# A hybrid S5 / forgetting-attention decoder step on 8 cores: where four small pieces of work stand

## The chip, the cores and the metric

The program runs on all 8 cores of one Trainium2 chip. Each core works alone on its own slice of the tokens: there is no collective. The metric is the device time in microseconds of the slowest core, and the time of a kernel is the median of several executions. A profile is one further execution, recorded on its slowest core (core 1 here).

Engines are named as in the profile: PE is TensorE (PEld its weight load), DVE is VectorE, ACT is ScalarE, POOL is GpSimd, SP is SyncE, which here only issues DMAs.

## The reference, cut to what matters

One layer of a decoder, in float32, on 512 prompt tokens and 8 sequences of 4 new tokens with 2048 cached positions each:

```python
z = rms_norm(x, norm_g) @ w_in
u, q, k, v, f_logit, gate_ssm, gate_att = split(z)      # q, k are normed once more per head
logf = log_sigmoid(f_logit + b_f)
# S5 branch: a diagonal complex state per group, scanned over the tokens
h[t] = a_bar * h[t-1] + b_bar @ u[t]
y = gelu(real(c @ h) + d * u);  y_ssm = y * sigmoid(y @ w_glu + b_glu)
# attention with forget gates: a prompt form and a form over the paged cache
k_past = cache_k[page_table];  v_past = cache_v[page_table]          # 16 pages of 128 rows per sequence
p = softmax(concat([q @ k_past * scale + decay, q @ k * scale + ...])) ;  y_att = p @ concat([v_past, v])
merged = sigmoid(gate_ssm) * (y_ssm @ w_br_ssm) + sigmoid(gate_att) * (y_att @ w_br_att)
x = x + merged @ w_out
xn = rms_norm(x, norm_ffn_g)
x = x + (silu(xn @ w_ffn_gate) * (xn @ w_ffn_up)) @ w_ffn_down
```

`rms_norm` multiplies every token by 1/sqrt(mean(x*x) + eps): one number for each of the 516 tokens that a core holds.

## The kernel before, in words

**Tiling.** A core owns 68 tokens (64 of the prompt, and the 4 new ones of one sequence) but computes u, k and v for a window of 516 tokens, which ends at its own. Every weight matrix is cut into units of 128 x 1024 floats (512 KB). For each unit SP issues a load into a buffer `w_raw`, ACT copies it rounded into `w_hi` (L426), DVE writes the rest `w_raw - w_hi` over it as `w_lo` (L434), and PE makes three products of it (high by high, high by low, low by high).

**Stages.** PE takes the units in one written order. First 48 window steps (`win`, m = 0 to 47, the products of L458, about 6 us each), two for each 128 columns of u, k and v; into them are set the 16 units of q (behind steps in `Q_STEPS`) and 24 of the 64 gate units (behind m = 39 to 46). Then 40 gate steps (k = 0 to 39, L444 to L448), which also carry the prompt attention (`PAIR_STEP`, `PAIR_EACH`: four pairs of heads), the scores of the cached keys (`DEC_STEP`: page p behind step `DEC_STEP + 2p`) and the sums of y (from `Y_STEP` = 30). Then w_glu (8 units, during which the decode probabilities are turned and the first V pages used), both branch matrices, w_out, the gate and up matrices and the down matrix of the FFN.

**Order.** Nothing is scheduled by a tool: each engine runs its own instruction stream in the written order and waits on semaphores. So an instruction that waits holds all behind it on its engine. The loads have 4 to 10 `w_raw` buffers (`RAW_SLOTS`), and a load is issued when the unit before it in its buffer is used up. The ring of 10 begins behind the last window step (unit `U_REST`); four of its buffers and the first K page buffers lie where the window's x was, and are free only when the window is finished (`s_used` at `U_REST`) and ACT has copied the core's own columns (`s_xo`).

**The token roots.** PE sums the squares of the tokens by matmuls of `ones` (L1145). In the middle of window step 2 `spread_sums` (L1203 to L1221) spreads the sums over all partitions with the matrix `spread` (L1210) and also makes a form with the tokens on the partitions (L1216). ACT takes square roots of both (`roots`, L900 to L913), DVE inverts them with one Newton step (`inverse`, L1648 to L1653): `rstd` is 128 x 516, `f_root` 128 x 5. The first window tile can leave PSUM only with `rstd` (L1731), and PE's step m = 4 waits for that tile (L1228).

**GpSimd.** POOL spreads u for the product with B (`uz`, L741 to L746), then runs the state recurrence, three instructions for each of the 4 decode and 64 prompt positions (`next_state`, L765 to L770), then negates `c_t`, stores k and the states, and only then issues the indirect gathers of the pages (`gather`, L809 to L814): a ring of four buffers for K, six for V.

**Softmax of the decode rows.** DVE takes the maximum behind k = 38 (`NEW_STEP`), ACT exponentiates 128 x 2048 scores at the first step of w_glu (L1037), and PE turns them behind the third (L1464, L1468).

Of the kernel before, what the change touches and what calls it, by code (L numbers as in the profile page):

```python
# [53 lines left out]
Q_STEPS, G_STEPS = (33, 34, 35, 36, 37), tuple(range(39, 47))  # L54
# [4 lines left out]
def unit_order():  # L59

    order, q, g = [], 0, 0
    for m in range(N_WIN * UW):
        order.append(("win", m))
        if m in Q_STEPS:
            n = 2 * UD - q if m == Q_LAST else SMALL
            order += [("q", q + k) for k in range(n)]
            q += n
        if m in G_STEPS:
            order += [("gate", g + k) for k in range(SMALL)]
            g += SMALL  # L70
# [48 lines left out]
DEC_STEP = 5  # L119
# [52 lines left out]
def build(nc, a):  # L172
# [108 lines left out]
    newton = in_v("newton", [P, 2, T])  # L281
# [18 lines left out]
    spread = in_w("spread", [P, P])  # L300
# [250 lines left out]
    s_ones = sem("ones_ready")  # L551
    s_ssum, s_ssev = sem("tile_squares_summed"), sem("square_sums_copied")
# [52 lines left out]
    with nc.Block() as block:  # L605
# [57 lines left out]
        def _(pool):  # L663
# [77 lines left out]
            step(pool, pool.memset(uz[:, :, :, :], 0.0))  # L741
            for j in range(4):
                r = slice(32 * j, 32 * j + 32)
                step.also(pool.tensor_copy(uz[r, :, j, :], u_own[r, :, :]))
            step.settle(pool)
            pool.sem_inc(s_uz, 1)  # L746
# [48 lines left out]
            step.also(pool.tensor_copy(coef[:, 0, 0, :], a_bar[:, 0, :]))  # L795
# [12 lines left out]

# [7 lines left out]

            step.also(pool.tensor_copy(st_own[:, :, :, 0], hs[:, :, :, OWN_P - 1]))
# [18 lines left out]
        def _(act):  # L836
# [23 lines left out]
            hi_to(act, u_win(1))  # L860
            window_hi(3)
            squares(1)
# [36 lines left out]
            def roots():  # L899
# [24 lines left out]
            for m in range(N_WIN * UW):  # L924
# [3 lines left out]
                hi_to(act, ahead[u_win(m)])  # L928
                for kind, n, u in small_behind(m):
# [56 lines left out]
            for k in range(N_GATES * UD - G_EARLY):  # L986
# [40 lines left out]
            for n in range(N_GLU * UH):  # L1027
# [7 lines left out]
                if n == 0:  # L1035
                    act.wait_ge(s_dmax, 1)
                    act.activation(scores[:, :], scores[:, :], ACT.Exp, bias=dec_stat[:, 1:2],  # L1037
                                   accum_out=dec_sum[:, 0:1])
# [1110 lines left out]
```

## Time and profile before

| | |
|---|---|
| median of 3 runs | 1095.49 us (1093.96 to 1096.0) |
| the profiled execution, its own time | 1100.29 us |
| its span on the slowest core | 1098.1 us (the cores: 1089.4 to 1098.1) |
| PE busy | 1023.7 us, 93% |
| DVE busy | 781.4 us, 71% |
| ACT busy | 606.6 us, 55% |
| POOL busy | 314.3 us, 29% |
| HBM read | 268.40 MB |
| mean TensorE clock granted, core 1 | 0.984 |

How to read it: busy is the time in which an engine ran an instruction; matmuls are pipelined, so a PE that is busy need not be at its peak. The page cuts the span into 40 slices of 27.45 us. The chain of waits follows the work that ended last back to what released it at each step. A wait row gives the engine and tile that waited, the engine and tile that it waited for, the time in total, how often, and the longest.

### The profile page before, as it was taken

What the parts mean: (1) busy time and instruction counts of PE and PEld (TensorE: products, weight loads), DVE (VectorE), ACT (ScalarE), POOL (GpSimd) and SP (SyncE); (2) the same over time, 40 slices, a digit from 0 to 9 for tenths busy, and PEclk for the clock granted to TensorE, in tenths of its full rate; (3) what the DMA queues carried; (4) which work ended last, traced back from release to release, by engine and by line L of the source; (5) the groups of instructions that cost most, each with busy time, mean ns of one, the idle gap of its engine ahead of it and who ended that gap; (6) DMA issues with size and microseconds to landing.
All of it is one profiled execution on the core that took longest, in us unless ns stands there. A gap on an engine that the chain in (4) does not pass through costs nothing.

```text
span 1098.1 us, 15987 instructions; the slowest of 8 cores (1089.4 to 1098.1 us)
## 1 busy us (share of the span) xinstructions
PE 1023.7 (93%) x6196; PEld 693.9 (63%) x6196; DVE 781.4 (71%) x993; ACT 606.6 (55%) x737; POOL 314.3 (29%) x513
## 2 busy tenths in 40 slices
PE   5899999999989998799888998999999999999998
PEld 4799999999868885445554554544544444444443
DVE  5977778655765547376665987887877778777776
ACT  5513343323443436355764777776766666666665
POOL 2684440465998888221140000000000000000000
PEclk9989999999999999799899999999999999999999
DMA  8412140323764559999999999999999999999996
GB/s 271 155 61 78 59 134 22 88 78 110 219 194 155 185 203 276 260 314 292 302 294 325 319 325 334 323 331 325 330 331 322 335 320 338 324 324 334 323 334 215
DMA packets 75451, 270.63 MB, mean 246 GB/s; under 512 B 10140, under 2 KB 10308, under 8 KB 74540
## 3 DMA queue, kind: packets, MB, share of 16 engines
q1 hardware_dynamic: 68976, 251.12, 70.6%
q0 software_dynamic: 5248, 18.22, 5.7%
q8 instruction: 49, 0.80, 0.3%
q10 hardware_dynamic: 1152, 0.28, 0.1%
q14 instruction: 26, 0.21, 0.1%
HBM read 268.40 MB, written 1.18 MB: 245 GB/s over the span
## 4 chain that ended last, share of the span: by engine, by line
PE 37%; DMA 31%; POOL 14%; DVE 9%; ACT 5%; issue 4%; SPq 0%; POOLq 0%; ACTq 0%; DVEq 0%
DMA w_raw<-w_up 17%; PE ps L458 15%; DMA w_raw<-w_down 8%; PE ps L448 6%; DVE w_lo L434 6%; POOL h_prod L767 5%; PE ps L444 5%; PE ps L445 4%; POOL h_t L769 4%; POOL hs L770 4%; ACT w_hi L426 3%; DMA x_raw<-x_t 2%; DMA page<-cache_v,idx 2%; PE ps L1175 1%; DMA w_raw<-w_out 1%
## 5 line engine op out<-in xcount | busy, mean ns | idle before, releaser
L434 DVE TENSOR_TENSOR w_lo<-w_raw,w_hi 128x1024 fp32r<-128x1024 f32 x464 | 570.6, 1237 | 274.4 <-ACT w_hi L426 268.4
L426 ACT ACTIVATE w_hi<-w_raw 128x1024 fp32r<-128x1024 f32 x464 | 489.3, 1059 | 442.2 <-PE ps L458 133.5
L458 PE MATMUL ps<-xn_hi,w_hi 128*128 128x258 f32 x768 | 163.4, 295 | 2.9 <-DVE stage L1731 2.9
L458 PE MATMUL ps<-xn_lo,w_hi 128*128 128x258 f32 x768 | 158.3, 288 | 0.0
L444 PE MATMUL ps<-w_hi,x_hi 128*68 128x512 f32 x352 | 140.5, 399 | 5.0 <-ACT w_hi L426 4.4
L445 PE MATMUL ps<-w_hi,x_lo 128*68 128x512 f32 x352 | 138.4, 393 | 0.0
L458 PEld LDWEIGHTS ps<-xn_hi,w_hi 128*128 128x128 f32 x768 | 123.5, 195 | 6.7 <-DVE stage L1731 3.1
L458 PEld LDWEIGHTS ps<-xn_lo,w_hi 128*128 128x128 f32 x768 | 122.4, 195 | 0.2
L448 PE MATMUL ps<-w_lo,x_hi 128*68 128x512 f32 x352 | 115.9, 410 | 6.4 <-DVE w_lo L434 1.4
L458 PE MATMUL ps<-xn_hi,w_lo 128*128 128x258 f32 x768 | 100.9, 284 | 0.0
L458 PEld LDWEIGHTS ps<-xn_hi,w_lo 128*128 128x128 f32 x768 | 96.4, 190 | 0.4 <-issue 0.4
L448 PEld LDWEIGHTS ps<-w_lo,x_hi 128*68 128x68 f32 x352 | 39.6, 138 | 67.5 <-DVE w_lo L434 58.2
L444 PEld LDWEIGHTS ps<-w_hi,x_hi 128*68 128x68 f32 x352 | 48.5, 138 | 51.1 <-ACT w_hi L426 19.1
L444 PE MATMUL ps<-w_hi,h_hi 128*68 128x512 f32 x176 | 70.3, 399 | 1.1 <-ACT w_hi L426 1.0
L445 PE MATMUL ps<-w_hi,h_lo 128*68 128x512 f32 x176 | 69.2, 393 | 0.0
L445 PEld LDWEIGHTS ps<-w_hi,x_lo 128*68 128x68 f32 x352 | 48.6, 138 | 26.4
L448 PE MATMUL ps<-w_lo,h_hi 128*68 128x512 f32 x176 | 58.4, 413 | 3.0
L767 POOL TENSOR_TENSOR h_prod<-hs,coef 128x128 f32<-128x128 f32 x66 | 50.2, 761 | 5.2
L769 POOL TENSOR_TENSOR h_t<-h_prod 128x64 f32<-128x64 f32 x68 | 43.5, 640 | 5.3
L448 PEld LDWEIGHTS ps<-w_lo,h_hi 128*68 128x68 f32 x176 | 18.9, 138 | 35.5 <-DVE w_lo L434 32.4
L770 POOL TENSOR_TENSOR hs<-h_t,hs 128x64 f32<-128x64 f32 x68 | 38.8, 570 | 5.3
L444 PEld LDWEIGHTS ps<-w_hi,h_hi 128*68 128x68 f32 x176 | 24.2, 138 | 25.4 <-ACT w_hi L426 9.1
(392 smaller groups left out, 1273.2 us busy)
## 6 DMA issues: line engine op xcount, KB each, us to landing
w_raw<-w_up SPq DMA_DIRECT2D x176, 512.0 KB, 12.7
w_raw<-w_down SPq DMA_DIRECT2D x88, 512.0 KB, 12.8
w_raw<-w_gate SPq DMA_DIRECT2D x64, 512.0 KB, 6.2
w_raw<-w_kvu SPq DMA_DIRECT2D x48, 512.0 KB, 5.2
w_raw<-w_out SPq DMA_DIRECT2D x32, 512.0 KB, 8.4
w_raw<-w_q SPq DMA_DIRECT2D x16, 512.0 KB, 5.0
w_raw<-w_br_ssm SPq DMA_DIRECT2D x16, 512.0 KB, 8.6
w_raw<-w_br_att SPq DMA_DIRECT2D x16, 512.0 KB, 6.4
```

The source lines that it names most:

```text
L426: act.activation(w_hi[hi_slot[n]][:, :], w_raw[s][:, :], ACT.Copy).then_inc(s_hi, 1)
L434: eng.tensor_tensor(w_lo[s][:, :], w_raw[s][:, :], w_hi[hi_slot[n]][:, :].bitcast(F32), ALU.subtract)\
L444: pe.matmul(out, hi(KU * j + kt), whi[:, cols], start=j == 0 and kt == 0, stop=False)
L445: pe.matmul(out, lo(KU * j + kt), whi[:, cols], start=False, stop=False)
L448: mm = pe.matmul(out, hi(KU * j + kt), wlo[:, kt * NT:(kt + 1) * NT], start=False, stop=j == units - 1 and kt == KU - 1)
L458: mm = pe.matmul(ps[:, bank + half, 0:HT], w[:, kt * P:(kt + 1) * P], x[:, s * KW + kt, half * HT:(half + 1) * HT], start=first, stop=last ...
L767: step(pool, pool.tensor_tensor(h_prod[:, :, :, :], x.unsqueeze(1).broadcast_to([P, 2, 2, STILES]), coef[:, :, :, :], ALU.mult))
L769: step(pool, pool.tensor_tensor(h_t[:, :, :], h_prod[:, :, 0, :], h_prod[:, :, 1, :], ALU.add))
L770: step(pool, pool.tensor_tensor(hs[:, :, :, t], h_t[:, :, :], hs[:, :, :, t], ALU.add))
L1175: mm = pe.matmul(ps[:, 5, m * 16 * BLOCKS:(m + 1) * 16 * BLOCKS], pw_nat[:, w % 2, s, g, :, :].rearrange("p c n -> p (c n)"), u_nat[:, w / ...
```

## The change

Four pieces of work move, and one of them changes its form:

1. **Token roots.** The 516 sums are no longer spread over the partitions. The root and its inverse are made on `f_root` alone (tokens on partitions), and behind window step 2 five matmuls with a broadcast column of `f_root` against the identity spread the finished inverses; ACT copies them into `rstd`. The squares of the first two groups come earlier on PE and ACT.
2. **q** stands behind four window steps (four units each) instead of five.
3. **GpSimd.** The first four K gathers are issued before the last four of the 64 positions, `DEC_STEP` goes from 5 to 7, and the copies of u into `uz` go from POOL to ACT.
4. **Places by one or two units.** The decode exponentials stand in ACT's last gate step; the turn of the prompt probabilities, the sums behind it and the first turn of the glu stand one unit later.

```diff
-Q_STEPS, G_STEPS = (33, 34, 35, 36, 37), tuple(range(39, 47))
+Q_STEPS, G_STEPS = (33, 34, 35, 36), tuple(range(39, 47))
-            n = 2 * UD - q if m == Q_LAST else SMALL
+            n = 2 * UD // len(Q_STEPS)
-DEC_STEP = 5
+DEC_STEP = 7
...
@@ gpsimd
-            step(pool, pool.memset(uz[:, :, :, :], 0.0))
-            for j in range(4):
-                r = slice(32 * j, 32 * j + 32)
-                step.also(pool.tensor_copy(uz[r, :, j, :], u_own[r, :, :]))
-            step.settle(pool)
-            pool.sem_inc(s_uz, 1)
+            pool.memset(uz[:, :, :, :], 0.0).then_inc(s_uz, 1)
...
             for x, t in [(h_run[:, :, :], 0)] + [(hs[:, :, :, t - 1], t) for t in range(1, OWN_P)]:
+                if t == OWN_P - 4:
+
+                    pool.wait_ge(s_used, U_REST)
+                    pool.wait_ge(s_xo, 2)
+                    for i in range(K_RING):
+                        gather(i)
                 next_state(x, t)
...
-            pool.wait_ge(s_used, U_REST)
-            pool.wait_ge(s_xo, 2)
-            for i in range(N_PAGES + K_RING):
+            for i in range(K_RING, N_PAGES + K_RING):
                 gather(i)
@@ scalar
             hi_to(act, u_win(1))
+            squares(1)
             window_hi(3)
-            squares(1)
...
-                act.activation(two(rstd[:, :]), pair(3), ACT.Sqrt, scale=1.0 / D_MODEL, bias=eps)
-                act.activation(two(newton[:, 0, :]), pair(3), ACT.Identity, scale=1.0 / D_MODEL, bias=eps)\
-                   .then_inc(s_root, 1)
...
+                if m == 2:
+
+                    act.wait_ge(s_rturn, 1)
+                    act.activation(rstd[:, 0:SEQ], ps[:, 6, :], ACT.Copy)
+                    act.activation(rstd[:, SEQ:T], ps[:, 7, 0:DEC_SEQ], ACT.Copy).then_inc(s_rspr, 1)
...
+                if m == BU_STEP - 1:
+
+                    act.wait_ge(s_uz, 1)
+                    for j in range(4):
+                        r = slice(32 * j, 32 * j + 32)
+                        act.activation(uz[r, :, j, :], u_own[r, :, :], ACT.Copy).then_inc(s_uz, 1)
...
+                if k == NEW_STEP + 1:
+                    act.wait_ge(s_dmax, 1)
+                    act.activation(scores[:, :], scores[:, :], ACT.Exp, bias=dec_stat[:, 1:2],
+                                   accum_out=dec_sum[:, 0:1])
...
@@ tensor
-                pe.wait_ge(s_wfg, 2)
-                for half in range(2):
-                    pe.matmul(ps[:, 6 + half, 0:HT], spread[:, :], ss_pad[:, half * HT:(half + 1) * HT],
-                              start=True, stop=True)
...
+                if m == 2:
+
+                    pe.wait_ge(s_rtok, 1)
+                    pe.wait_ge(s_tab, 48)
+                    for b in range(5):
+                        at_b = (6, b * P) if b < 4 else (7, 0)
+                        cols = min(P, T - b * P)
+                        mm = pe.matmul(ps[:, at_b[0], at_b[1]:at_b[1] + cols], f_root[:, 0, b:b + 1].broadcast_to([P, P]),
+                                       ident[:, 0:cols], start=True, stop=True)
+                    mm.then_inc(s_rturn, 1)
...
-                if at_k == 4 and 0 <= pr < 4:
+                if at_k == 5 and 0 <= pr < 4:
                     prompt_turn(pr)
-                if at_k == 6 and 0 <= pr < 4:
+                if at_k == 7 and 0 <= pr < 4:
                     prompt_values(pr)
...
-                if n == UH:
+                if n == UH + 1:
                     glu_turn(0)
@@ vector
             magnitude()
+            eng.wait_ge(s_root, 2)
+            inverse(f_root[:, 0, :], f_root[:, 1, :], f_root[:, 2, :])
+            eng.sem_inc(s_rtok, 1)
             lo_to(eng, first_ahead)
...
-                if m == 1:
-                    eng.wait_ge(s_root, 2)
-                    inverse(rstd[:, :], newton[:, 0, :], newton[:, 1, :])
                 lo_to(eng, ahead[u_win(m)])
                 if m == 1:
+                    eng.wait_ge(s_rspr, 1)
                     inverse(r_own[:, 0:1], r_own[:, 1:2], r_own[:, 2:3])
```

On DVE, before the first window tile leaves PSUM (`stage<-ps,rstd`), the order before is, from the last units of the setup on:

```order
L434 TENSOR_TENSOR w_lo_190<-w_raw_176,w_hi_204 128x1024
L434 TENSOR_TENSOR w_lo_191<-w_raw_177,w_hi_201 128x1024
L1650 RECIPROCAL rstd<-rstd 128x516
L1651 SCALAR_TENSOR_TENSOR newton<-rstd 128x516
L1579 TENSOR_TENSOR newton<-newton 128x516
L1653 SCALAR_TENSOR_TENSOR rstd<-newton,rstd 128x516
L434 TENSOR_TENSOR w_lo_192<-w_raw_178,w_hi_202 128x1024
L1650 RECIPROCAL r_own<-r_own 68x1
```

and in the changed kernel it is, at the same place (the numbers behind the names only tell buffers apart):

```order
L1660 RECIPROCAL f_root<-f_root 128x5
L1661 SCALAR_TENSOR_TENSOR f_root<-f_root 128x5
L1589 TENSOR_TENSOR f_root<-f_root 128x5
L1663 SCALAR_TENSOR_TENSOR f_root<-f_root 128x5
L432 TENSOR_TENSOR w_lo_188<-w_raw_174,w_hi_202 128x1024
L432 TENSOR_TENSOR w_lo_189<-w_raw_175,w_hi_199 128x1024
L432 TENSOR_TENSOR w_lo_190<-w_raw_176,w_hi_200 128x1024
L1660 RECIPROCAL r_own<-r_own 68x1
```

The four instructions of 516 columns are gone, and the four of 5 columns, which stood behind the first tile, stand ahead of three units.

On POOL, at the end of the recurrence (`h_prod`, `h_t`, `hs` are one position), the order before is:

```order
L767 TENSOR_TENSOR h_prod<-hs,coef 128x128
L769 TENSOR_TENSOR h_t<-h_prod 128x64
L770 TENSOR_TENSOR hs<-h_t,hs 128x64
L805 TENSOR_SCALAR c_t<-c_t 128x32x32
L807 DMA k_out<-k_t 1024x1x68
L817 COPY st_own<-hs 128x64
L818 COPY st_own<-hs 128x64
L820 DMA st_out<-st_own 128x128
L813 DMA page_134<-cache_k,idx 128x1024
```

and in the changed kernel, from four positions before the end (eleven more instructions of these positions stand where the dots are):

```order
L793 DMA page_132<-cache_k,idx 128x1024
L793 DMA page_133<-cache_k,idx 128x1024
L793 DMA page_135<-cache_k,idx 128x1024
L793 DMA page_136<-cache_k,idx 128x1024
...
L764 TENSOR_TENSOR hs<-h_t,hs 128x64
L813 TENSOR_SCALAR c_t<-c_t 128x32x32
L815 DMA k_out<-k_t 1024x1x68
L817 COPY st_own<-hs 128x64
L818 COPY st_own<-hs 128x64
L820 DMA st_out<-st_own 128x128
L793 DMA page_132<-cache_k,idx 128x1024
```

The first four gathers stand ahead of twelve instructions of the recurrence and of the two stores; the fifth, which needs the first page used, still stands behind all of them.

## Rows read from the trace of the kernel before

**Rows 1.** The page: GB/s in the 40 slices of the span.

```profile
GB/s 271 155 61 78 59 134 22 88 78 110 219 194 155 185 203 276 260 314 292 302 294 325 319 325 334 323 331 325 330 331 322 335 320 338 324 324 334 323 334 215
```

**Rows 2.** Stretches: bounds, length, busy PE PEld DVE ACT POOL, granted clock, DMA share, GB/s.

```profile
420.00:450.00 30.00, 16.64 (x86) 9.10 (x85) 16.23 (x17) 12.10 (x13) 19.11 (x21) 0.77 0.99 258
450.00:600.00 150.00, 132.87 (x1139) 76.31 (x1137) 93.45 (x115) 88.61 (x106) 30.54 (x28) 0.97 0.96 303
600.00:700.00 100.00, 96.11 (x427) 55.01 (x426) 86.90 (x94) 74.26 (x85) 0.00 (x0) 1.00 1.00 324
700.00:1090.00 390.00, 376.89 (x1504) 184.99 (x1502) 308.62 (x268) 266.41 (x265) 0.00 (x0) 1.00 0.99 327
```

**Rows 3.** Waits of PE: total us, times, longest.

```profile
PE ps L1361 <- DMA page<-cache_k,idx: 12.8, 1, 12.8
...
PE ps L1254 <- DVEq L1754: 4.6, 1, 4.6
PE ps L1464 <- ACT new_sc L1039: 4.2, 1, 4.2
PE ps L1335 <- DVE prob L1870: 3.8, 2, 2.6
PE ps L458 <- DVE stage L1731: 2.9, 1, 2.9
```

**Rows 4.** Short stretches behind PE's waits, and one at full clock.

```profile
54.56:60.60 6.04, 6.04 (x28) 6.04 (x29) 5.32 (x23) 0.00 (x0) 5.18 (x17) 0.51 0.04 12
60.60:66.60 6.00, 6.00 (x52) 6.00 (x51) 5.41 (x18) 1.06 (x1) 5.29 (x18) 1.00 0.28 87
329.57:333.60 4.03, 4.03 (x24) 4.03 (x25) 1.82 (x2) 0.87 (x2) 3.48 (x8) 0.58 0.00 0
447.36:453.00 5.64, 5.64 (x27) 3.21 (x28) 0.61 (x1) 1.06 (x1) 0.94 (x1) 0.50 1.02 283
```

**Rows 5.** PE from window step 2 to step 4: start, length, instruction, [idle before].

```profile
38.45 1.14 PE L1210 MATMUL ps<-ss_pad,spread 128*128 128x258 f32 x4
...
54.56 0.80 PE L458 MATMUL ps<-xn_hi,w_hi 128*128 128x258 f32 x2 [2.91 <-DVE stage L1731]
```

**Rows 6.** DVE in order of time, up to the first window tile.

```profile
37.29 0.18 DVE L1629 TENSOR_SCALAR disc<-disc 128x32 f32<-128x32 f32 x1
...
46.05 3.36 DVE L1650 RECIPROCAL rstd<-rstd 128x516 f32<-128x516 f32 x1
...
51.72 1.22 DVE L434 TENSOR_TENSOR w_lo<-w_raw,w_hi 128x1024 fp32r<-128x1024 f32 x1
...
53.82 0.69 DVE L1731 TENSOR_TENSOR stage<-ps,rstd 128x516 f32<-128x516 f32 x1
```

**Rows 7.** DVE at the norm of q.

```profile
328.09 1.36 DVE L1579 TENSOR_TENSOR q_nat<-q_nat,q_stat 68x1024 f32<-68x1024 f32 x1
```

**Rows 8.** POOL at the end of the recurrence, in order of time.

```profile
419.08 0.52 POOL L767 TENSOR_TENSOR h_prod<-hs,coef 128x128 f32<-128x128 f32 x1
...
429.37 2.77 POOL L805 TENSOR_SCALAR c_t<-c_t 128x1024 f32<-128x1024 f32 x1 [0.20 <-POOL hs L770]
...
436.17 1.04 POOL L813 DMA_INDIRECT page<-cache_k,idx  x1 [0.27 <-issue]
...
448.75 0.94 POOL L813 DMA_INDIRECT page<-cache_k,idx  x1 [7.89 <-PE ps L1361]
```

**Rows 9.** PE: window's end, and scores of pages 0, 1 and 5.

```profile
420.47 0.60 PE L1201 MATMUL ps<-ident,stage 128*128 128x128 f32 x4
...
447.36 1.08 PE L1361 MATMUL ps<-page,qz 128*32 128x128 f32 x16 [12.80 <-DMA page<-cache_k,idx]
...
453.40 0.64 PE L1361 MATMUL ps<-page,qz 128*32 128x128 f32 x16
...
472.95 0.64 PE L1361 MATMUL ps<-page,qz 128*32 128x128 f32 x16
```

**Rows 10.** ACT ahead of the decode exponentials.

```profile
538.95 1.05 ACT L426 ACTIVATE w_hi<-w_raw 128x1024 fp32r<-128x1024 f32 x1
```

More of the change, by code:

```diff
@@ L280, in build @@
     in_v = Area(o_v, o_v1)
-    newton = in_v("newton", [P, 2, T])
     disc = in_v("disc", [P, 14, STILES])
@@ L299, in build @@
     ss_pad = in_w("ss_pad", [P, T])
-    spread = in_w("spread", [P, P])
     b_t = at("b_t", [P, KH, 2, P], F32, o_u)
@@ L551, in build @@
     s_ones = sem("ones_ready")
+    s_rtok, s_rturn, s_rspr = sem("tokens_rstd_ready"), sem("rstd_spread"), sem("rstd_ready")
     s_ssum, s_ssev = sem("tile_squares_summed"), sem("square_sums_copied")
@@ L794, in _, with gather @@
             pool.wait_ge(s_const, 80)
+            def gather(i):
+                if page_before[i] is not None:
+                    pool.wait_ge(s_pgu, page_before[i] + 1)
+                pool.indirect_dma_start(page[page_slot[i]][:, :], None, a["cache_k" if i < N_PAGES else "cache_v"],
+                                        bass.IndirectOffsetOnAxis(ap=idx[:, i % N_PAGES:i % N_PAGES + 1], axis=0))\
+                    .then_inc(s_page[page_slot[i]], 16)
             step.also(pool.tensor_copy(coef[:, 0, 0, :], a_bar[:, 0, :]))
@@ L807, in _ @@
             pool.dma_start(a["k_out"], k_t[:, :, PAST:T]).then_inc(s_out, 16)
-            def gather(i):
-                if page_before[i] is not None:
-                    pool.wait_ge(s_pgu, page_before[i] + 1)
-                pool.indirect_dma_start(page[page_slot[i]][:, :], None, a["cache_k" if i < N_PAGES else "cache_v"],
-                                        bass.IndirectOffsetOnAxis(ap=idx[:, i % N_PAGES:i % N_PAGES + 1], axis=0))\
-                    .then_inc(s_page[page_slot[i]], 16)
             step.also(pool.tensor_copy(st_own[:, :, :, 0], hs[:, :, :, OWN_P - 1]))
@@ L1005, in _ @@
                        .then_inc(s_gate, 1)
+                if k == NEW_STEP + 1:
+                    act.wait_ge(s_dmax, 1)
+                    act.activation(scores[:, :], scores[:, :], ACT.Exp, bias=dec_stat[:, 1:2],
+                                   accum_out=dec_sum[:, 0:1])
+                    act.activation(new_sc[:, 1, :], new_sc[:, 0, :], ACT.Exp, bias=dec_stat[:, 1:2],
+                                   accum_out=dec_sum[:, 1:2]).then_inc(s_dex, 1)
                 if k == Y_STEP + 5:
@@ L1034, in _ @@
                     glu_gate(0)
[L1035 to L1038, printed above, removed]
-                    act.activation(new_sc[:, 1, :], new_sc[:, 0, :], ACT.Exp, bias=dec_stat[:, 1:2],
-                                   accum_out=dec_sum[:, 1:2]).then_inc(s_dex, 1)
                 b = n - PROB_STEP
@@ L1182, in bu @@
                 if t == 0:
-                    pe.wait_ge(s_uz, 1)
+                    pe.wait_ge(s_uz, 5)
                     pe.wait_ge(s_disc, 32)
@@ L1230, in _ @@
                 if m == 0:
-                    window_product(pe, n, bank, s, fresh=True)
+                    window_product(pe, n, bank, s, fresh=True, before_low=lambda: sum_squares(0))
                     sum_f(1)
-                    sum_squares(0)
                     sum_f(2)
@@ L1272, in _ @@
                     else:
-                        pe.wait_ge(*((s_lf, 1) if t else (s_root, 3)))
+                        pe.wait_ge(*((s_lf, 1) if t else (s_rspr, 1)))
                     for b in range(BLOCKS):
@@ L1662, in _ @@
                 window_lo(t)
-            eng.tensor_copy(spread[:, :], sel_f[:, 0:1].broadcast_to([P, P])).then_inc(s_wfg, 1)
             angles()
@@ L1672, in log_sigmoid @@
                 blocks = lambda x: x.rearrange("p (b h) -> p b h", h=HEADS)
-                eng.wait_ge(s_root, 3)
-                inverse(f_root[:, 0, :], f_root[:, 1, :], f_root[:, 2, :])
                 mul(blocks(z), blocks(ps[:, 7, Z_COL:Z_COL + 5 * HEADS]), f_root[:, 0, :].unsqueeze(2).broadcast_to([P, 5, HEADS]))
@@ L1870, in _ @@
                     eng.tensor_scalar(prob[:, e, :], prob[:, e, :], stat[:, e, 3:4], None, ALU.mult).then_inc(s_pp, 1)
-                if at_k == 4 and 0 <= pr < 4:
+                if at_k == 5 and 0 <= pr < 4:
                     eng.wait_ge(s_ppt, pr + 1)
```

## The prediction, made before the changed kernel ran

> **What bounds the kernel now.** I read the page's row of transfer rates first [rows 1]. One slice is 27.45 us. From the eighteenth (467 us) on every slice but the last stands at 292 to 338 GB/s; before it none is above 276 and most are below 200. So there are two regimes. Up to the end of the window at 420.5 us [rows 9] transfers have room and PE's own stream sets the time; behind it the weights do. The stretches say it more finely [rows 2]: from 700 us on the 16 DMA engines are busy 99% at 327 GB/s and PE waits for bytes. From 600 to 700 it is 324, from 450 to 600 only 303, and from 420 to 450 258, with a clock of 0.77 and PE busy for 16.6 of 30 us.
>
> Then PE's waits, longest first, each asked whether it lies ahead of the window's end (where all of it counts) or behind it (where it counts only as far as bytes can follow) [rows 3]. Ahead: 4.6 us on q, 2.9 on the first window tile. Behind: 12.8 on the first K page, 4.2 on the decode exponentials, 3.8 in two on the prompt probabilities. Last the granted clock behind the longer waits [rows 4]: after 54.56 it is 0.51 for 6.0 us and 28 matmuls are recorded, where the next 6.0 us at 1.00 hold 52; 0.58 for 4.0 us after q; 0.50 for 5.6 us after the page. These are the two levels, 1.2 and 2.4 GHz. Each of these waits thus costs its length and a slow stretch behind it.
>
> **The change, part by part.**
>
> *Token roots.* Now `rstd` is made by four DVE instructions of 516 columns, from 46.05 to the unit at 51.72 [rows 6], 5.7 us; the tile leaves PSUM at 53.82 to 54.51, and PE starts at 54.56 after 2.9 us idle [rows 5]. In the change four instructions of 5 columns do it. As bound from the nearest row I take the 0.18 us of a small DVE operation [rows 6], four of them 0.7 us, so 5.0 us leave the chain. Added are five matmuls (at most 1.14 us by the group of four wide ones at 38.45 [rows 5]; I take 0.6, so that with the 1.1 removed 0.5 remains as gain) and two copies on ACT, which overlap step 3 on PE. What is late next: nothing; the tile is ready near 49.5, and PE, shifted earlier by little, comes to it near 51.2. So the wait of 2.9 goes whole. The slow stretch: 28 matmuls took 6.04 us and would take 28 × 6.0/52 = 3.2, a gain of 2.8. Sum 2.9 + 2.8 + 0.5 = 6.2. It may fail by the clock: PE's spread still waits behind DVE's angles, whose last operation begins at 37.29 [rows 6], and PE arrives there earlier, so an idle stretch may open ahead of 38.45 and be followed by slow matmuls. Without the clock's 2.8 it is 3.4. Bounds 3.4 to 6.2; I take 5.5, near the upper, since the idle stretch ahead would be shorter than the 2.9 us that goes.
>
> *q.* Behind m = 36 stands the last q unit instead of m = 37, so two full window steps (12 us by the 6.2 of one) lie between it and the first use of q. At present the normed q ends at 328.09 + 1.36 = 329.45 [rows 7], and with one step of cover PE waits 4.6 [rows 3]. One more step covers 6.2, above 4.6 by 1.6. The wait goes, with the slow stretch: 4.03 us at 0.58 [rows 4] would take 4.03 × 0.58 = 2.3, so 1.7. Sum 6.3, bounds 4.6 and 6.3; I take 6.2.
>
> *`uz`.* Four copies go from POOL to ACT ahead of the product with B. POOL's end is set later, so I cost it at nothing; its price if ACT were late is a fraction of a microsecond, since ACT is busy for half of the time.
>
> So the window ends 5.5 + 6.2 = 11.7 us earlier, at 408.8.
>
> *Gathers.* Now POOL ends the recurrence at 429.37, then makes `c_t` (2.77), two stores and two copies, and issues the first gather at 436.17; the page is used at 447.36, 11.2 us later [rows 8, 9]. The four last positions took 429.37 − 419.08 = 10.3 us. In the change the gathers stand at position 60. POOL's recurrence starts only with the product of B, so it moves by the first 5.5 us, not by 11.7: 413.6. But DVE's dense stretch begins behind the window's end, now at 408.8, and POOL's positions slow beside it; I add 2.4 us and have 416. The page then lands at 416 + 11.2 = 427.2. PE without its wait would have been at step k = 5 at 447.36 − 12.8 = 434.6, and at k = 7 some 3.3 us later (the 6.0 us to 453.40 [rows 9] less the 2.8 of the slow stretch) at 437.9, and is now 11.7 earlier: 426.2, or 425 with a prompt turn's wait gone. A wait of about 2 us is left of 12.8, against bounds of 0 and 4. Gain 10.6 to 12.8, and of the slow stretch (5.64 us at 0.50, so 2.8) all or half. On PE 10.6 + 1.4 = 12, bounds 9 and 15.6.
>
> What is late next is the fifth gather. Behind four issues (1.04 + 0.27 us each by the first, 5.2 in all), four positions (10.3), `c_t` and the stores (436.17 − 429.37 = 6.8) it is issued at 416 + 22.3 = 438.3 and its page lands at 449.5. PE needs it at k = 15. Now page 1 is used at k = 7 (453.40) and page 5 at k = 15 (472.95), 19.55 us later [rows 9]; from the 427.2 at which k = 7 gets its page that is 446.8. So some 2.7 us of wait come back there, 5 if the positions beside dense DVE work are slower still; I count 2.
>
> *Places.* The turns of the prompt probabilities one step later cover most of 3.8 (a step is 1.4 us, the longest wait 2.6 [rows 3]): 3. The exponentials start where `ya_hi` and the unit at 538.95 stood [rows 10]; of 4.2 that frees about 1.5.
>
> PE's own chain behind the window thus gives 12 + 3 + 1.5 − 2 = 14.5, and with the window's 11.7 some 26 us.
>
> *What bytes allow.* Behind the window the stream must carry the same bytes: 30 × 0.258 + 150 × 0.303 + 100 × 0.324 = 85.6 MB between 420 and 700 us [rows 2]. At 327 GB/s, the rate of the tail, this takes 261.8 us of the 280: at most 18.2 come back. At 318, about midway between 327 and the 311 that 450 to 700 show together, it takes 269.2: 10.8. I take this, since pages and small packets still stand among the weights. PE's 14.5 is above, so bytes decide: 10.8. The tail behind 700 is carried at the same rate as now and gains nothing.
>
> **Sum.** 11.7 + 10.8 = 22.5 us. The profiled execution took 1100.29, so 1077.8; the median shown is 1095.49, 0.44% lower, and the same 22.5 give 1073.0.
>
> **The rivals.**
>
> *The DMA engines were full already.* Their share is 0.99 from 420 to 450 though only 258 GB/s flow [rows 2]; if that is what small packets and gathers cost wherever they stand, nothing behind the window is recovered and only 11.7 stays: 1083.8. Against it stands that the same share carries 327 in the tail. The Trainium skill, "DMA: Bandwidth & Descriptors", section "Issuing engines are not separate DMA queues", says that transfers of all issuing engines run on the same 16 DMA engines and interleave; by that rule the earlier pages only push weights back, which is this rival. The share of 0.99 agrees with it.
>
> *The wait reappears*, at the fifth page (k = 15) for 5 us and more, or the clock falls at the start (3.4 instead of 5.5), with the exponentials giving nothing: the sum is 16 to 18.5, so 1077 to 1079.5. For it: the 446.8 against 449.5 above.
>
> *All is recovered*, 11.7 + 18.2 = 29.9: 1065.6. For it only the tail's rate, against it that 450 to 600 shows 303 although PE is busy there for 132.87 of 150 us.
>
> *Slower: the gathers hold POOL.* An issue took 1.04 us where DVE was half idle; now four stand inside the recurrence, in DVE's dense stretch, where POOL's instructions are slowed already (10.3 us for four positions). If one took g us, the fifth page lands at 449.5 + 4 (g − 1.04), and PE waits for it from 446.8 on. It eats the whole 22.5 when 2.7 + 4 (g − 1.04) reaches 22.5, at g = 6.0; at 8 us the time is 1095.49 + 8.0 = 1103.5. No row shows an issue above 1.04. Beside it: the Trainium skill, "SBUF — State Buffer", section "A bandwidth-pool intuition that's wrong (but worth ruling out)", states that a GpSimd-issued DMA of about 620 ns took about 3100 ns beside a DVE copy, since GpSimd can't write descriptors while DVE holds the shared port. By that figure, as an estimate, four issues would cost 12.4 us.
>
> **Chances.** The forecast's case, 1067 to 1080.5 with bytes deciding: 0.56. Full already: 0.17. Wait reappears: 0.12. All recovered: 0.08. Slower: 0.04. Nothing seen, because disturbed elsewhere: 0.03. Below 0.2% (2.2 us) a measurement of this kernel can't tell a difference. Only the slower case lies above it, to which I add 0.01 for an unknown cost: faster 0.92, same 0.03, slower 0.05. The range takes in the second case: 1066 to 1086.
>
> **What would show it.** In the profile after: the first tile out of PSUM near 50 us and no wait ahead of m = 4, with a clock of 1.00 from 52 to 60; no wait on q near 320; the first gather at 416 and a page wait under 4 us; the next wait, if any, at page 4; the exponentials directly behind the last sigmoid; 318 GB/s or more between 409 and 590. Wrong would be: over 16 us gained ahead of 410 or under 8; a page wait over 5; a rate there that stays at 303, which gives the first rival; an issue of a gather over 3 us, which gives the last.

## The result, and the profile after

The changed kernel takes 1077.25 us (median of 4, 1076.93 to 1079.88) against 1094.92 for the kernel before beside it: a ratio of 0.984, 95% interval 0.9825 to 0.9854, so 17.5 us, 16 to 19. Forecast were 1073.0 and a gain of 22.5. The profiled execution took 1077.21 with a span of 1075.4 on its slowest core, core 3. In some executions the cores of one die run some per cent longer at a lower granted clock; the medians and ratios below are of the others.

The page's rates in 40 slices, now of 26.89 us; the answer to [rows 1]:

```profile
GB/s 281 135 93 68 60 138 21 89 62 105 214 211 180 190 206 277 279 322 333 319 317 316 337 329 338 325 326 336 323 343 323 329 335 325 343 325 339 326 327 222
```

Stretches of the changed kernel on core 3, columns as in [rows 2]; the last two answer to [rows 4]:

```profile
420.00:450.00 30.00, 27.00 (x169) 14.26 (x167) 21.23 (x25) 16.51 (x18) 23.39 (x25) 1.00 1.01 285
450.00:600.00 150.00, 132.90 (x1093) 76.97 (x1094) 97.67 (x120) 92.13 (x111) 25.39 (x25) 0.95 0.99 321
600.00:700.00 100.00, 95.57 (x419) 53.70 (x418) 85.11 (x89) 73.67 (x85) 0.00 (x0) 1.00 1.00 332
...
42.00:47.37 5.37, 5.37 (x36) 5.37 (x35) 4.77 (x14) 1.77 (x3) 3.29 (x5) 0.68 0.00 0
47.37:53.40 6.03, 6.03 (x53) 6.03 (x52) 5.58 (x18) 0.84 (x3) 5.43 (x15) 1.00 0.26 90
```

From 420 to 450 PE is busy for 27 us where it was 16.6, at a clock of 1.00 where it was 0.77, and the transfers carry 285 GB/s for 258; from 450 to 600 it is 321 for 303. The two short stretches show that the low clock of the start has not gone; on these two cores it stands at 42 to 47 us instead of 54 to 60. Over all cores it is less tidy: in the kernel before the clock from 36 to 50 us was already 0.88 on cores 0, 2, 4 and 5 and 1.00 on the other four, and in the changed kernel it is 0.76 to 0.88 on all eight.

PE's waits in the changed kernel, against [rows 3]:

```profile
PE ps L1453 <- DMA page<-cache_v,idx: 4.3, 5, 1.7
PE ps L1366 <- DVE scores L1898: 3.2, 2, 1.9
PE ps L1474 <- ACT new_sc L1015: 2.7, 1, 2.7
PE ps L1194 <- ACT uz L957: 2.6, 1, 2.6
PE ps L1371 <- DMA page<-cache_k,idx: 2.5, 1, 2.5
PE ps L1354 <- DVE prob_t L1883: 2.2, 2, 1.3
...
PE ps L1345 <- DVE prob L1878: 1.3, 1, 1.3
PE ps L1213 <- ACT ss_pad L871: 1.1, 1, 1.1
```

The waits on the first tile and on q are gone. The page wait is 2.5 us and belongs to another page, the exponentials' is 2.7 instead of 4.2, and two rows are new against core 1 of before: `uz`, now made by ACT, and `ss_pad`, the square sums, ahead of the spread (0.6 to 1.1 us on every core now, 0.8 on core 2 alone before). POOL and PE at the end of the recurrence, in order of time, against [rows 8, 9]:

```profile
418.61 1.65 POOL L793 DMA_INDIRECT page<-cache_k,idx  x1 [0.41 <-POOL hs L764]
...
423.27 2.00 POOL L793 DMA_INDIRECT page<-cache_k,idx  x1 [0.27 <-issue]
...
435.33 2.77 POOL L813 TENSOR_SCALAR c_t<-c_t 128x1024 f32<-128x1024 f32 x1 [0.20 <-POOL hs L764]
...
441.92 1.03 POOL L793 DMA_INDIRECT page<-cache_k,idx  x1 [0.27 <-issue]
```

```profile
429.33 0.65 PE L1371 MATMUL ps<-page,qz 128*32 128x128 f32 x16
...
454.65 1.08 PE L1371 MATMUL ps<-page,qz 128*32 128x128 f32 x16 [2.46 <-DMA page<-cache_k,idx]
```

The first gather is issued at 418.6 and PE finds page 0 landed; the fifth, issued at 441.9, is there 12.7 us later, and PE waits 2.5 us for it. Over the cores the first gather is issued at 414.4 to 421.4 us, the wait on page 0 is at most 0.3 us, and that on a later K page 1.2 to 5.1 us on seven cores and nothing on core 7.

**Where the time went, by stage.** One row on one core is a poor ruler here: PE's wait on q before is 4.6 us on core 1 and 2.7 to 4.9 on the others. So I took, in each core's trace, the first (for the window's end the last) start of one group of PE rows, and its median over the 8 cores, in us. The kernel before stands there twice: as first profiled, and profiled again (experiment e4). "Turned" stands for PE's transposes of a tile: powers, q, exponentials and `x` at L1166, L1264, L1474 and L1530 of the changed kernel; the product with B is L1194, the window's end the last product of L456, page 0 the first matmul of L1371, the first V page that of L1453.

| | powers turned | product with B | q turned | window's end | page 0 used | exponentials turned | first V page | `x` turned | median span |
|---|---|---|---|---|---|---|---|---|---|
| before | 81.4 | 213.4 | 328.1 | 419.5 | 445.9 | 542.6 | 552.5 | 636.4 | 1095.0 |
| before, again (e4) | 81.9 | 214.1 | 328.2 | 419.2 | 445.1 | 541.8 | 551.9 | 634.9 | 1088.9 |
| changed | 78.2 | 211.1 | 322.4 | 411.8 | 429.2 | 524.0 | 533.2 | 618.9 | 1072.9 |
| e1 roots only | 78.5 | 210.6 | 324.7 | 415.8 | 440.5 | 537.2 | 547.4 | 630.5 | 1084.0 |
| e2 gathers only | 81.2 | 213.4 | 328.0 | 418.8 | 436.5 | 533.3 | 542.6 | 626.2 | 1080.0 |
| e3 all but gathers | 77.5 | 210.2 | 321.6 | 410.9 | 440.3 | 535.8 | 544.3 | 628.2 | 1082.2 |
| e10 q only | 82.7 | 214.3 | 325.8 | 415.1 | 445.1 | 542.1 | 552.5 | 635.8 | 1089.5 |
| e11 gathers late | 78.0 | 211.3 | 322.6 | 411.9 | 441.9 | 530.1 | 539.5 | 622.4 | 1075.0 |
| e8 no places | 78.3 | 212.3 | 325.3 | 414.6 | 432.4 | 530.5 | 539.8 | 623.5 | 1077.8 |
| e5 `uz`, decay early | 78.2 | 209.1 | 320.4 | 409.6 | 427.0 | 523.6 | 532.3 | 617.3 | 1071.4 |
| e6 and sums early | 76.2 | 207.1 | 318.2 | 407.5 | 425.3 | 522.0 | 531.4 | 615.5 | 1070.9 |
| e7 and fifth page early | 76.2 | 207.1 | 318.4 | 407.6 | 425.1 | 521.9 | 531.0 | 615.2 | 1069.9 |
| e12 gathers 8 ahead | 76.2 | 207.1 | 318.2 | 407.6 | 425.7 | 523.9 | 533.3 | 616.2 | 1071.5 |
| e9 fewer bytes | 77.2 | 210.4 | 321.8 | 411.0 | 428.9 | 517.9 | 527.2 | 611.8 | 1066.0 |

Against e4 the change gains 7.4 us up to the window's end and 8.6 more up to `x`; nothing is gained or lost behind it (16.0 at `x` and 16.0 at the end). Forecast were 11.7 and 10.8. Each row of the table is one execution, so differences of 1 us between two rows say little.

### The profile page after: what moved, and what is told of

The parts are those of the page before. It is cut to its first block, busy times and chain, and to the rows that moved or that the text cites. A ratio compares the mean times of both kernels' runs of the same rounds, so it can differ in the third digit from the quotient of the medians.

```text
span 1075.4 us, 15992 instructions; the slowest of 8 cores (1065.4 to 1075.4 us)
## 1 busy us (share of the span) xinstructions
PE 1017.6 (95%) x6202; PEld 692.8 (64%) x6202; DVE 775.0 (72%) x988; ACT 607.6 (57%) x741; POOL 312.4 (29%) x509
## 4 chain that ended last, share of the span: by engine, by line
PE 34%; DMA 33%; POOL 15%; DVE 8%; ACT 4%; issue 4%; SPq 0%; POOLq 0%; ACTq 0%; DVEq 0%
PE ps L456 16%; DMA w_raw<-w_up 15%; DMA w_raw<-w_down 10%; DVE w_lo L432 5%; PE ps L446 5%; POOL h_prod L761 5%; POOL hs L764 4%; POOL h_t L763 4%; PE ps L442 4%; PE ps L443 3%; ACT w_hi L424 3%; DMA w_raw<-w_out 2%; DMA w_raw<-w_gate 2%; DMA page<-cache_v,idx 2%; DMA x_raw<-x_t 1%
## 5 line engine op out<-in xcount | busy, mean ns | idle before, releaser
L456 PE MATMUL ps<-xn_hi,w_hi 128*128 128x258 f32 x768 | 160.7, 291 | 0.0
L456 PE MATMUL ps<-xn_lo,w_hi 128*128 128x258 f32 x768 | 156.4, 285 | 0.1
L456 PEld LDWEIGHTS ps<-xn_hi,w_hi 128*128 128x128 f32 x768 | 120.8, 191 | 3.6 <-issue 1.6
L456 PEld LDWEIGHTS ps<-xn_lo,w_hi 128*128 128x128 f32 x768 | 119.8, 191 | 0.9 <-DVE xn_lo L1655 0.5
L456 PE MATMUL ps<-xn_hi,w_lo 128*128 128x258 f32 x768 | 102.1, 286 | 0.0
L456 PEld LDWEIGHTS ps<-xn_hi,w_lo 128*128 128x128 f32 x768 | 97.6, 192 | 0.8 <-issue 0.8
L764 POOL TENSOR_TENSOR hs<-h_t,hs 128x64 f32<-128x64 f32 x68 | 45.7, 673 | 5.3
```

The costliest lines, as they stand in the source:

```text
L456: mm = pe.matmul(ps[:, bank + half, 0:HT], w[:, kt * P:(kt + 1) * P], x[:, s * KW + kt, half * HT:(half + 1) * HT], start=first, stop=last ...
L764: step(pool, pool.tensor_tensor(hs[:, :, :, t], h_t[:, :, :], hs[:, :, :, t], ALU.add))
```

## The experiments

Each gives its ratio to the kernel before beside it with the 95% interval; the changed kernel stands at 0.984.

**e1: the token roots alone** (the roots' part of the diff put on the kernel before).

> The kernel before with the new token roots alone. My theory now: the two profiles show that the roots bring 3.3 us (first powers turned at 81.4 us before and 78.2 us after, medians over cores), not the 5.5 of the prediction, since PE falls to the low clock ahead of the spread; POOL's chain moves by the same 3.3, so this goes through to the end: ratio 0.997, 1091.6 us. Rival of the prediction's sum: 5.5 us, 1089.4. Rival of absorption: behind the window the bytes decide, and a start 3.3 us earlier is worth under 1 us, 1094.

Measured: 1091.1 us, ratio 0.9964 (0.9949 to 0.9979), so 2.3 to 5.6 us. The table has 3.4 us at the powers and at the window's end, and 4.4 at `x`. The time alone rules out absorption but not quite the 5.5; it is the powers in the trace that speak for the lower size. It goes through to the end undiminished, as POOL's chain moves with it: the median start of the first gather is 430.8 us, for 434.0 in e4.

**e2: the early gathers and `DEC_STEP` alone.**

```diff
-DEC_STEP = 5
+DEC_STEP = 7
+                if t == OWN_P - 4: ... for i in range(K_RING): gather(i)
```

> The kernel before with the four early gathers and DEC_STEP 7 alone. My theory: the wait of 12.8 us on the first page goes, since the page lands near 434 us and PE comes to step 7 at 438; 10 to 12 us are gained as far as bytes allow: ratio 0.990, 1084. Rival (the DMA engines were full already): at most 2 us, 1093. In the trace the wait on the page should be under 1 us and the fifth page's wait of 2.5 to 5 us absent, since PE comes there later than in the full change.

Measured: 1088.0, ratio 0.9934 (0.9918 to 0.995), 7.2 us; 8.7 at `x`. Above the rival's 2, below my 10 to 12. No core has a wait on a K page of 0.9 us or more, the fifth page's included; but every core waits 1.8 to 6.4 us for DVE's `scores` or `prob_t` in its place. The slowest core:

```profile
PE ps L1447 <- DMA page<-cache_v,idx: 5.2, 5, 1.3
PE ps L1468 <- ACT new_sc L1043: 4.5, 1, 4.5
...
PE ps L1360 <- DVE scores L1894: 3.3, 1, 3.3
PE ps L1348 <- DVE prob_t L1879: 2.9, 2, 2.3
```

**e3: all but the gathers.**

> The full change without its part on the gathers (they stand behind the recurrence again, DEC_STEP is 5). My theory: the window ends 7.7 us earlier, POOL only 3.3, so the wait on the first page grows from 12.8 to about 17 us; all that PE gained by q is given back there, and the total gain is 3.3 us of the roots and up to 4 of the moved places: 1088 to 1091.6. Rival (bytes decide and the place of the gathers is worth nothing): the same time as the full change, 1077.

Measured: 1087.5, ratio 0.9934 (0.992 to 0.9947). The window ends 8.3 us earlier, but page 0 is used at 440.3, only 4.8 earlier, and PE waits 15.4 us on the slowest core:

```profile
PE ps L1367 <- DMA page<-cache_k,idx: 15.4, 1, 15.4
```

So the gathers' part is worth 7.2 us alone and 10 us on top of the rest; the rest is worth 7.2 without them. Together they bring 17.5: each half needs the other, though the intervals (1.5 us each) leave the size of that surplus open.

**e4: the kernel before, again.**

> The kernel before, unchanged. It shows the noise and whether its first profile (span 1098.1 us, own time 1100.3) is typical of its median of 1094.9. Theory: it isn't; a second profile has a span near 1093, with the difference in the stretch behind 640 us where bytes decide. Rival: the profiled execution always takes 5 us more, and the span is near 1098 again. The ratio should be 1.000 within 0.001.

Measured: ratio 1.0004 (0.9991 to 1.0017), the profiled execution 1094.06 with a span of 1091.9. The first profile of before was not typical: to `x` the two agree within 1.5 us, but behind it the first took 458.6 us, the second 454.0, as the changed kernel does. The rate there tells them apart:

```profile
640.00:1090.00 450.00, 433.42 (x1746) 216.49 (x1745) 357.57 (x321) 310.91 (x319) 0.00 (x0) 1.00 0.99 327
```

```profile
640.00:1080.00 440.00, 423.39 (x1730) 217.10 (x1729) 353.18 (x319) 307.27 (x316) 0.00 (x0) 1.00 1.00 332
```

The first fence is of the first profile, core 1, the second of e4, core 5; from 640 to 1060 us all cores of the first carry 328 or 329 GB/s and all of e4 330 or 331. What makes that difference is open. Taken from span to span, 22.7 us would have been put down to the change; 5 of them are this.

**e5: `uz` and decay early.** In the changed kernel ACT copies `uz` behind a unit for which it waits 8.03 us, and DVE makes `decay` behind that unit's low part:

```profile
207.85 1.06 ACT L424 ACTIVATE w_hi<-w_raw 128x1024 fp32r<-128x1024 f32 x1 [8.03 <-DMA w_raw<-w_kvu]
208.81 2.67 ACT L957 ACTIVATE uz<-u_own 32x544 f32<-32x544 f32 x4
```

Both are put ahead.

```diff
@@ scalar, vector: step m = 24
+                (the uz copies)   (the decay of LATER_STEP)
                 hi_to(act, ahead[u_win(m)])   lo_to(eng, ahead[u_win(m)])
-                (the uz copies)   (the decay of LATER_STEP)
```

> The changed kernel, with ACT's four copies into uz ahead of the unit that ACT waits 8 us for (w_hi of window step 24), and DVE's two decay instructions ahead of its w_lo. My theory: PE's wait of 2.6 us ahead of the product with B, which the changed kernel has in place of 1.7 us before, goes, and 2.6 us are gained at the window's end and at the end: 1074.7 us. Rival (bytes decide behind the window): the window ends 2.6 us earlier and the end moves by under 1 us: 1076.5.

Measured: ratio 0.9839 (0.9815 to 0.9862). The wait is gone, the window ends 2.2 us earlier than in the changed kernel and `x` comes 1.6 earlier; the time isn't distinguishable from the changed kernel's.

**e6: and the square sums early.** The two lines move up from behind ACT's two Sin instructions.

```diff
+            act.wait_ge(s_ssum, KD)
+            act.activation(two(ss_pad[:, :]), pair(3), ACT.Copy).then_inc(s_ssev, 1)
             act.wait_ge(s_ang, 1)
```

> As e5, and ACT copies the square sums before it waits for DVE's angles. My theory: PE's 1.1 us of waiting ahead of the spread go and with them the slow stretch of some 5 us at half clock between 42 and 47 us, so 3 us more than e5, 1071.7; it would show that the missing 2.2 us of the roots were this stretch. Rival: PE then waits 1 us for the inverse on DVE, which is ready only at 44.6 us, the low clock comes again, and e6 equals e5 within 1 us.

Measured: ratio 0.9822 (0.9804 to 0.984). Against e5 it gains 2.0 us at the powers, 2.1 at the window's end, 1.8 at `x`, 0.5 at the end. The wait ahead of the spread is gone on every core. What the clock does then differs from core to core. On core 3 it falls all the same:

```profile
36.00:39.45 3.45, 3.45 (x33) 3.40 (x33) 3.00 (x12) 3.42 (x5) 0.00 (x0) 1.00 0.32 80
39.45:41.00 1.55, 1.55 (x9) 1.55 (x9) 1.33 (x7) 1.54 (x8) 0.00 (x0) 0.52 0.00 0
41.00:46.00 5.00, 5.00 (x37) 5.00 (x36) 4.31 (x15) 1.63 (x2) 2.43 (x5) 0.81 0.01 5
```

PE was recorded as busy all the time there, and what stands ahead of the fall are 22 matmuls of 2 and 8 columns, from 37.0 on:

```profile
37.03 0.23 PE L1213 MATMUL ps<-sel_f,ss_pad 128*68 128x2 f32 x2
37.12 1.16 PE L1217 MATMUL ps<-sel_f,ss_pad 128*128 128x2 f32 x10
38.20 1.28 PE L1220 MATMUL ps<-sel_f,f_pad 128*128 128x8 f32 x10
```

But core 1 runs the same 22 and keeps the full clock, even over a wait for the inverse:

```profile
36.00:41.00 5.00, 5.00 (x46) 4.95 (x46) 4.32 (x18) 4.96 (x12) 0.00 (x0) 1.00 0.13 32
41.00:46.00 5.00, 4.21 (x36) 4.01 (x35) 4.42 (x12) 1.76 (x4) 3.08 (x5) 1.00 0.31 105
```

```profile
36.50 1.16 PE L1217 MATMUL ps<-sel_f,ss_pad 128*128 128x2 f32 x10
37.58 1.28 PE L1220 MATMUL ps<-sel_f,f_pad 128*128 128x8 f32 x10
...
43.60 1.28 PE L1251 MATMUL ps<-ident,f_root 128*128 128x128 f32 x10 [0.79 <-DVEq L1678]
```

From 36 to 50 us the granted clock is 1.00 on cores 1, 2, 5 and 6 and 0.88 on the other four. e7 and e12, which start alike, have 0.88 on two and on four cores; the changed kernel has 0.76 to 0.88 on all eight, e5 on seven. So the wait is part of the reason for the slow stretch, and the small matmuls by themselves are not enough to bring it. The rival's wait for the inverse is there, 0.6 to 1.1 us on the four cores at full clock, but without the low clock that it was to bring. Why the other four fall is open.

**e7: and the fifth and sixth gathers ahead of `c_t` and the stores.**

```diff
             pool.sem_inc(s_scan, 1)
+            for i in range(K_RING, K_RING + 2):
+                gather(i)
```

> As e6, and the fifth and the sixth gather stand directly behind the recurrence, ahead of c_t, k_out and st_out. My theory: PE's wait on the fifth page (2.5 to 5 us on five of the cores seen) goes, and 1 to 2 us more are gained than in e6, as far as bytes allow: 1070.5. Rival: bytes decide, and it equals e6 within 0.5 us though the wait is gone.

Measured: 1075.1, ratio 0.9814 (0.9801 to 0.9827). Waits of over 1 us on a K page are left on two cores (1.8 us on page 0 on core 0, 1.5 and 2.2 on later pages on core 5); PE then waits for DVE instead. The slowest core:

```profile
PE ps L1356 <- DVE prob_t L1885: 6.0, 3, 3.7
PE ps L442 <- ACT w_hi L424: 5.0, 12, 0.9
PE ps L1455 <- DMA page<-cache_v,idx: 4.7, 5, 1.3
```

By the stage table it equals e6 (615.2 to 615.5 at `x`), as the rival had it. It has the lowest ratio of the whole kernels here, some 2 to 3 us below the changed one; e6 and e12 are not to be told from it.

**e8: without the moved places.**

> The changed kernel without the places moved by one or two units (exponentials, prompt turns and glu turn as before). My theory: PE waits 3.8 us for the prompt probabilities and 4.2 for the exponentials again, in place of about 4.5 and 2.7; at most 3 us are lost, and of these only what is not made up where bytes decide: 1078 to 1080. Rival of the prediction's sum: 4.5 us on PE and all of it lost, 1081.8.

Measured: 1082.7, ratio 0.9873 (0.9857 to 0.9889), 3.6 us more than the changed kernel. In its profile the window ended 2.8 us later, though nothing of the edit lies ahead of it, so part of this may be variation (behind PE's wait for `uz` the clock from 205 to 220 us was 0.89 on six of its cores, on two of the changed kernel's): from the window's end to `x` it takes 208.9 us against 207.1, 1.8 more. The places are thus worth about 1.8 to 3.6 us. Without them PE waits 4.2 to 4.6 us for the exponentials, with them 2.6 to 3.1.

**e9: fewer bytes behind the window.**

```diff
+    cut = lambda n: 768 if U_REST + 10 <= n < U_GLU else UNIT
...
+        sp.dma_start(w_raw[s][:, 0:c], src[:, 0:c]).then_inc(s_landed[s], 16)
```

> The changed kernel, but 30 of the 40 gate units behind the window (from the eleventh on) are loaded, split and so far rewritten in 768 of their 1024 columns; PE's products are as many and as long (a quarter of these units is stale, so the gates are not the reference's). 3.93 MB less are read, 12.0 us at 327 GB/s. My theory (bytes decide from the window's end to the end): the whole 12 us, or 10 at least, come out: 1065 to 1067. Rival (PE's own chain decides up to the branches, bytes only behind): under 5 us, 1073 or more.

A quarter of these units is stale, so the kernel's output is wrong; and ACT's copies and DVE's subtractions of them are shorter by a quarter too, so this is not a test of bytes alone.

Measured: 1070.2, ratio 0.9776 (0.9761 to 0.979), 7.0 us below the changed kernel, 7.1 at `x`. Neither theory: of 12.0 us of bytes 7 come out. The stretches from 410 to 550 us:

```profile
410.00:450.00 40.00, 35.51 (x212) 23.26 (x211) 23.71 (x27) 21.85 (x25) 29.28 (x36) 0.91 0.92 260
450.00:550.00 100.00, 95.09 (x845) 55.20 (x843) 62.44 (x90) 61.92 (x84) 25.52 (x24) 0.97 0.97 306
```

This is e9's slowest core, core 6. In the changed kernel, core 3, the same stretches read:

```profile
410.00:450.00 40.00, 37.00 (x230) 21.59 (x229) 28.41 (x32) 22.77 (x25) 32.11 (x37) 1.00 0.97 278
450.00:550.00 100.00, 88.56 (x769) 51.98 (x769) 62.33 (x83) 64.07 (x80) 22.57 (x22) 0.93 1.00 320
```

Over all cores the DMA share from 450 to 550 is 0.96 to 0.99 for 0.99 to 1.00, and PE is busy for 93 to 96 us of the 100 where it was 88 to 92; from 410 to 450 the cores of the two kernels overlap. So the loads, with the work on ACT and DVE that goes with them, do decide there. That PE's own chain lies only some 7 us behind them is the likely reading of the 5 us that did not come out; no run shows it by itself.

**e10: q alone.**

```diff
-Q_STEPS, G_STEPS = (33, 34, 35, 36, 37), tuple(range(39, 47))
+Q_STEPS, G_STEPS = (33, 34, 35, 36), tuple(range(39, 47))
```

> The kernel before with q behind four steps alone. My theory: the window ends 5.3 us earlier and PE waits those 5.3 us more for the first page (12.8 becomes 18), since POOL's recurrence, which issues the gathers, isn't moved: within 1 us of before, 1094 to 1095. Rival of the prediction's sum: 6.2 us at the end, 1088.9. Middle: bytes start 5.3 us earlier, which lets the ring fill, 2 us.

Measured: 1093.4, ratio 0.9985 (0.9976 to 0.9994), 1.6 us (0.7 to 2.6). The window ends 4.1 us earlier and page 0 is used at 445.1, as in e4: PE waits 12.5 to 17.0 us for it (8.7 to 13.8 in e4). The slowest core:

```profile
PE ps L1361 <- DMA page<-cache_k,idx: 13.7, 1, 13.7
```

POOL even issues the first gather later, at 438.3 us for 434.0 in e4 (medians): the recurrence starts where it did (at 216 to 220 us in both) but takes longer, presumably beside DVE's work, which comes earlier now. What little comes through lies near the middle guess of 2 us; in the one profile nothing of it is seen at `x` (635.8 for 634.9).

**e11: the gathers behind the recurrence, `DEC_STEP` kept at 7.**

> The changed kernel with DEC_STEP 7 kept but the first four gathers behind the recurrence and the stores again. It tells the place of the gathers from the step of the scores. My theory: the issue goes from 418 to about 436 us, the page lands at 447, PE comes to step 7 at 427 and waits 20 us; of that bytes hide a part as in e3: near e3, 1085 to 1088. Rival: DEC_STEP did most of it, 1080.

Measured: 1084.2, ratio 0.9899 (0.9883 to 0.9914). PE waits 9.6 to 12.9 us for page 0, not 20: the first gather is issued at 434.4 (median), the page is used 5.2 to 9.1 us behind that and not 11.2, and PE comes to it at 426.8 to 434.6, later than the 427 that I had taken. So the early issue is worth 6.5 us (0.9899 to 0.984) and `DEC_STEP`, against e3, 3.8.

**e12: the gathers eight positions ahead, on e6.**

> As e6 (uz, decay and sums early), with the four gathers eight positions before the end instead of four. The window's end (408) then releases them, not the recurrence: issued near 410, page 0 lands near 421, with PE at step 7 at 424. My theory: e6 has no wait on page 0 on half of the cores, and where it has 7 to 8 us on others the fifth page is the one, which is issued behind all positions still, so nothing more is gained: equal to e6 within 1 us. Rival: the waits of e6 of 7 to 8 us are on page 0 and go, for 1.5 to 3 us: 1073.

Measured: ratio 0.9818 (0.9802 to 0.9835), equal to e6. The window's end releases the first gather now, and the longest wait on a K page, the fifth's, is 8.2 us on the slowest core, 2.1 to 11.0 on the others:

```profile
409.96 1.06 POOL L793 DMA_INDIRECT page<-cache_k,idx  x1 [2.95 <-PE ps L456]
...
441.76 1.94 POOL L793 DMA_INDIRECT page<-cache_k,idx  x1 [0.27 <-issue]
```

POOL waits 2.95 us there with the recurrence behind it, and the fifth gather, behind all positions, comes no sooner.

## Why the prediction was right in its result, and where its steps missed

**Token roots: mis-sized.** Forecast 5.5 (3.4 to 6.2), measured 2.9 to 3.7 at the powers (the changed kernel and e1, against both profiles of before). The wait is gone. Two terms were too large. The clock's 2.8 us was not gained: the slow stretch stands at 42 to 47 us instead of 54 to 60, which the prediction had named as its lower bound and did not take. Core 1's stretch of 6.0 us at 0.51 [rows 4] was also among the longest: on four of the eight cores the clock from 50 to 62 us was 1.00 before the change already. e6 shows that the new wait for the square sums is part of the reason, and that 2.0 us are to be had from it. And 2.91 us [rows 5] was core 1's: ahead of the first tile PE waits 0.5 to 2.9 us over the cores of the first profile, and 1.9 to 3.2 with the wait that most of them have on the second.

**q: the mechanism right, the size 1 to 2 us too large.** Forecast 6.2; from the product with B to the window's end the changed kernel and e10 gain 4.3 to 5.4 us, by the profile of before that they are held against. The 4.6 us of [rows 3] was near the largest of the eight cores, whose median is 3.7.

**`uz`: the step that failed outright.** I costed the move to ACT at nothing, with ACT busy for half of the time. But ACT's stream is in order, and the copies stand behind a unit whose transfer it waits for: 8.03 us idle, the copies from 208.8 to 211.5 us, and PE waiting 2.6 us for them (1.1 to 3.2 over the cores) where at most 2.6 us of waiting on `decay` stood, 1.7 on core 1. From the powers to the product with B the changed kernel takes 0.7 to 0.9 us more than before. An average load is no cover; the instruction ahead is what counts. e5 gets 2.2 us back at the window's end, with `decay` moved too, so it doesn't tell the two apart.

So the window gained 7.4 to 7.7 us, not 11.7. By the prediction's own sign ("under 8" gained ahead of 410) this part of it was wrong.

**Gathers: right, and the row that was late next too.** First gather forecast at 416, seen at 418.6; a wait on page 0 of 2 us forecast, none seen; the fifth gather at 438.3 forecast, 441.9 seen, 2.7 us of wait forecast, 2.5 seen. That last agreement is in part luck: PE came to the fifth page at 452.2 and not 446.8, and the page was there at 454.7 and not 449.5, two misses of 5 us that cancel, and other cores wait up to 5.1 us. The rival that the gathers hold POOL fell: in the dense stretch they took 0.96 to 2.00 us, against 1.04 [rows 8]. By the figure of the Trainium skill, "SBUF — State Buffer", section "A bandwidth-pool intuition that's wrong (but worth ruling out)", of about 3100 ns beside a DVE copy, four would have been 12.4 us, as an estimate; they took 5.9 us, and no single one reached it. The 3100 ns are of a whole DMA, though, and these rows are of the issues alone.

**Places.** Forecast 4.5 on PE (3 and 1.5), of which bytes would swallow most; e8 has 1.8 to 3.6 us at the end. The exponentials' wait was 4.2 us on every core before and is 2.6 to 3.1 now, 1.1 to 1.6 less, near the 1.5 forecast.

**Bytes.** Forecast 10.8 behind the window, measured 8.6. From 420 to 700 core 3 carries 321 GB/s, where the forecast assumed 318; but from 409 to 590, where the prediction asked for 318 or more, it carries 311 (309 to 323 over the cores). e9 fits with loads that bind, and corrects the picture: with 12 us of them gone the end moves by 7, so something else, most likely PE's chain, is close. e6, e7 and e12 gain 4 us at the window's end and by their ratios keep 2.0 to 2.8 of it; the waits on K pages that come back on many of their cores (up to 8.3 us in e6, 11.0 in e12) may take a part. The rival that the DMA engines had been full already fell with e2, which gains 7.2 us with the same bytes and an unmoved window: a share of 0.99 at 258 GB/s [rows 2] was not a full pipe. What the Trainium skill says in "DMA: Bandwidth & Descriptors", section "Issuing engines are not separate DMA queues", is that all transfers interleave on the same 16 engines. The changed kernel's trace agrees: from 415 to 460 us on core 3 POOL's queue (gathers and stores) takes 26.6% of the 16 engines' time and that of the weights 72.6%, nearly the whole together. A busy share still isn't bytes.

**The rival nearest to the time.** That the fifth page's wait reappears with 5 us and more, or the clock falls at the start, with the exponentials giving nothing, gave 1077 to 1079.5 and had a chance of 0.12; the time is 1077.25. Its clock did fall at the start and the roots did give 3.4; the fifth page's wait came with 4.5 to 5.1 us on three cores; the exponentials did give. The range held because it had been drawn to take this case in; the point, 1073.0, was 5 us too large a gain.

**The comparison itself.** The first profile of before was 5 us slower behind 640 us than its like. I made the sum against its own time, and took the gain over to the median, so the forecast wasn't hurt; a reader of only the two spans would be.

## What to carry to other kernels

A wait ahead of a point that another engine sets is worth little by itself: q alone ended the window 4.1 us earlier and gained 1.6, the rest coming back as a longer wait on the page; free the other engine's chain first, or with it. Before moving work to a half-idle engine in a kernel with written order, look at the instruction just ahead of the new place, not at the engine's load. And read a wait from all cores before you price it, and ask of a slow stretch of the clock whether its cause moves with the change: it may only change its place, and one core's trace doesn't tell its cause.

## What the runs showed of the hardware that was not expected

The granted clock fell to 0.52 on core 3 of e6 without any recorded wait of PE ahead of it, behind 22 matmuls of 2 and 8 columns, and stayed at 1.00 on core 1 behind the same ones and a wait of 0.79 us. A DMA share of 0.99 carried 258 GB/s around the gathers of the kernel before and 327 to 332 in streams of weights. Behind 640 us the same kernel ran at 327 GB/s in one profile and at 332 in another, which is 5 us of the whole.
